# Order of a round in the delta rule's scan: preparations two rounds ahead first, then the scan's step, then the inverse

### What is the reference?

```python
gc = jnp.cumsum(blk(g), axis=-1)
diff = gc[..., :, None] - gc[..., None, :]
decay = jnp.where(incl, jnp.exp(jnp.where(incl, diff, 0.0)), 0.0)
A = jnp.where(strict, jnp.einsum('nbhid,nbhjd->nbhij', kb, kc) * decay, 0.0)
Tinv = lax.linalg.triangular_solve(A + eye, ..., unit_diagonal=True)
u = Tinv @ vb
w = Tinv @ (kb * jnp.exp(gc)[..., None])
def step(S, xs):
    v_new = ui - wi @ S
    att = jnp.einsum('bhid,bhjd->bhij', qi, ki) * di
    o = (qi * jnp.exp(gi)[..., None]) @ S + att @ v_new
    S = S * jnp.exp(gl)[..., None] + jnp.einsum('bhcd,bhce->bhde', ki * jnp.exp(gl - gi)[..., None], v_new)
```

### What does the change do?

In the round's loop of TensorE, ScalarE and VectorE the generators of `g_decay` move from behind `g_inverse` to ahead of `g_scan`. GpSimd's and SyncE's programs stay. The same edit is made three times:

```diff
             def gdn(l):
                 for s_ in range(-2, 9):
-                    parts = [g_scan(l, s_, d) for d in range(2) if 0 <= s_ < 8]
+                    parts = [g_decay(l, s_ + 2, d) for d in range(2) if s_ + 2 < 8]
+                    parts += [g_scan(l, s_, d) for d in range(2) if 0 <= s_ < 8]
                     parts += [g_inverse(l, s_ + 1, d) for d in range(2) if 0 <= s_ + 1 < 8]
-                    parts += [g_decay(l, s_ + 2, d) for d in range(2) if s_ + 2 < 8]
                     parts += [g_out(l, 2 * (s_ - 5) + i) for i in range(2) if s_ >= 5]
                     in_turn(*parts)
```

### Where does the old version spend its time?

The page is one execution under the profiler, slowest core; times in us unless marked ns, Lnnn a source line. Parts: engine busy times, 40 slices in busy tenths (PEclk is TensorE's granted clock), DMA queues, the critical chain, the costliest instruction groups (busy, mean ns, idle before and its releaser), DMA issues.

```text
span 1809.0 us, 31155 instructions; the slowest of 8 cores (1779.0 to 1809.0 us)
## 1 busy us (share of the span) xinstructions
PE 1439.3 (80%) x11348; PEld 969.5 (54%) x11348; DVE 857.9 (47%) x1615; ACT 704.3 (39%) x1314; POOL 447.4 (25%) x504
## 2 busy tenths in 40 slices
PE   0776578996799998677876767799959999968987
PEld 0543234664788887233343433346549988853433
DVE  0366121336566777223452651215556667742445
ACT  3467585442233333211133777735323332322210
POOL 0133000333535443000001330004343535420000
PEclk9998799998899999788998989999969999979999
DMA  9802643610000010654107031053000000052233
GB/s 212 114 20 33 80 55 44 83 25 13 1 3 23 25 24 6 100 70 69 25 1 125 19 65 24 3 81 40 13 12 1 25 1 24 25 87 46 48 65 116
DMA packets 92420, 83.61 MB, mean 46 GB/s; under 512 B 8048, under 2 KB 85872, under 8 KB 92272
## 3 DMA queue, kind: packets, MB, share of 16 engines
q0 software_dynamic: 65728, 58.04, 23.0%
q1 hardware_dynamic: 26544, 23.59, 4.4%
HBM read 128.90 MB, written 10.75 MB: 77 GB/s over the span
## 4 chain that ended last, share of the span: by engine, by line
PE 59%; DVE 12%; DMA 11%; issue 8%; ACT 8%; POOL 2%; DVEq 0%; ACTq 0%; POOLq 0%
PE pp L674 8%; PE pp L679 8%; PE pp L760 7%; DMA wr<-w_in 5%; ACT arena L927 4%; DVE arena L1068 4%; PE pp L418 4%; PE pp L755 3%; DMA wr<-w_mod 3%; PE pp L555 3%; PE pp L770 2%; DVE arena L1076 2%; PE pp L500 2%; PE ps L522 2%; PE ps L760 2%
## 5 line engine op out<-in xcount | busy, mean ns | idle before, releaser
L760 PE MATMUL pp<-hT,wr 128*128 128x512 bf16 x616 | 153.9, 395 | 32.5 <-DMA wr<-w_in 32.5
L927 ACT ACTIVATE arena<-pp 128x1024 bf16<-128x1024 f32 x160 | 156.7, 1022 | 51.0 <-PE pp L500 50.4
L1068 DVE TENSOR_TENSOR arena<-pp,arena 128x512 f32<-128x512 f32 (+2 forms) x141 | 87.1, 627 | 165.5 <-ACT arena L1048 145.3
L1068 DVE TENSOR_TENSOR arena<-twoI,pp 128x512 f32<-128x512 f32 x112 | 76.8, 685 | 144.1 <-PE pp L674 123.2
L1006 ACT COPY arena<-pp 128x512 f32<-128x512 f32 x80 | 46.9, 586 | 223.0 <-PE pp L679 223.0
L760 PEld LDWEIGHTS pp<-hT,wr 128*128 128x128 bf16 x616 | 61.5, 100 | 112.3 <-issue 44.7
L1550 POOL DMA_DIRECT2D wr<-w_in x32 | 28.5, 895 | 374.2 <-PE pp L755 185.0
L679 PE MATMUL pp<-arena 128*128 128x128 f32 x768 | 108.1, 284 | 12.0 <-DVE arena L1068 8.9
L1048 ACT ACTIVATE arena<-pp 128x512 f32<-128x512 f32 x77 | 46.0, 597 | 180.2 <-PE pp L760 176.5
L1068 DVE TENSOR_TENSOR arena<-arena 128x512 bf16<-128x512 f32 (+3 forms) x196 | 104.7, 552 | 18.5 <-POOL arena L1628 8.5
L522 PEld LDWEIGHTS ps<-arena 128*128 128x128 bf16 x1280 | 53.2, 100 | 106.8 <-issue 103.5
(11 more groups left out here) (306 smaller groups left out, 2837.3 us busy)
## 6 DMA issues: line engine op xcount, KB each, us to landing
wr<-w_in POOLq DMA_DIRECT2D x28, 1024.0 KB, 13.5
wm<-w_mod POOLq DMA_DIRECT2D x16, 512.0 KB, 6.1
wr<-w_br POOLq DMA_DIRECT2D x6, 1024.0 KB, 12.2
wr<-w_mod POOLq DMA_DIRECT2D x4, 1024.0 KB, 39.7
x<-xin SPq DMA_DIRECT2D x8, 512.0 KB, 17.2
wr<-w_o POOLq DMA_DIRECT2D x4, 1024.0 KB, 13.2
y<-x SPq DMA_DIRECT2D x8, 512.0 KB, 2.6
nckv<-arena SPq DMA_DIRECT2D x16, 128.0 KB, 1.7
```

The costliest lines, as they stand in the source:

```text
L760: x = pe.matmul(out=gl[:], lhsT=wgp[:, kc, (oc_ % 4) * 128:(oc_ % 4 + 1) * 128], rhs=hT[:, kc, hf * 512:(hf + 1) * 512], start=(kc == 0), ...
L927: act.activation(out=PT[idx % 2], in_=SP2.tile("S", l, idx)[:], func=AF.Exp, scale=SC).then_inc(*act_attn.up(("PT", l, idx)))
L1068: return dve.tensor_tensor(out=out, in0=in0, in1=in1, op=op)
```

### What were the times without the change?

| what | value |
|---|---|
| time, median of 3 runs | 1809.43 us |
| profiled execution, its own time | 1810.69 us |
| profiled execution, span of the slowest core (core 5) | 1809.0 us |
| spans of all cores | 1779.0 to 1809.0 us |
| busy: PE / DVE / ACT / POOL | 1439.3 / 857.9 / 704.3 / 447.4 us |
| PE busy in 600 to 650 us (scan of the first layer) | 46.75 of 50 us, granted clock 1.00 |
| DVE busy in the same stretch | 35.61 of 50 us |

### What was expected?

It took each scan round of 31 to 33 us as a ring of TensorE's inverse and VectorE's evictions. A net loss of 1.1 us in six rounds of two layers, 13 us, gave 1821 us, range 1804 to 1836.

### Did it help?

Slower: a run takes 1.1% more time than it did.

The changed kernel takes 1.0109 times the kernel before, 95% interval 1.0085 to 1.0133, so 19 to 20 us more. The two executions compared took 1827.43 and 1829.17 us, against 1809.10 to 1809.64 us (median 1809.43) in three executions of the kernel before; three more of the changed kernel (1861.10, 1925.05 and 1971.48 us) fell in a slower state of the chip, in which the cores of one die get a lower clock, and such executions stay out of every comparison and median here. The profiled execution is the one of 1829.17 us; its slowest core is core 3 with 1827.6 us.

The account below looks back on a forecast made before the run.

Parts of the forecast that it names:

- The transposes move 1.95 us back, the wait for the second one (0.27 us) goes: Round's start on TensorE: G ahead of the transposes makes N0 1.95 us later; the 0.27 us wait for the second transpose goes.
- The two subtractions delay the eviction by 1.2 us; together 1.6 us: VectorE's queue: subtractions ahead of E's eviction add 1.2 us; with 1.95 later N0, less 1.29 idle and 0.27 wait, 1.6 us.
- a round like the one at 586 us: Round in which VectorE idled 1.29 us before the eviction of E at 591.12; forecast to move that eviction by 1.6 us.
- its other kind of round: Round in which N0 is already late; its 1.54 us wait was to grow by the two subtractions, about 1.2 us.
- 0.3 us back from the early attT, k k and q k: Later in the round: qk and kk fill TensorE's gaps, attT leaves VectorE's queue ahead of E's eviction; gain 0.3 us.
- net 1.1 us a round: Loss at the round's start less the later gain: 1.1 us in each of six rounds in two layers, 13 us.
- The 1 us that the first round might win: First round of each layer: may win 1 us, as G no longer stands behind the wait for the inverse's start.
- The way to the other side: First layer: TensorE's waits for VectorE, 3.4 and 3.3 us, largely vanish; up to 13 us over both layers, so 1796 us.

### Why was the prediction right in its direction and too small?

**Main cause.** The change puts two short subtractions of the cumulated decays, which nothing was waiting for, ahead of the first eviction in each round of the inverse's product E by VectorE, and TensorE's next product X waits for that eviction. TensorE's wait ahead of X went from 3.3 us to 17.5 us over rounds 2 to 7 of the first layer (2.9 us in each). With VectorE's first part of the preparations (the subtractions and the mask additions that follow them) put back behind the inverse, and all else of the change kept, the kernel took 1808.72 us (ratio to the kernel before 0.9998, 0.9984 to 1.0011), against 1827 to 1829 us.

**What the loss is made of.** Rounds 2 to 6 of the first layer, free of start and end effects, took 158.3 us before and 168.6 us after, 10.3 us more. The kernels make a ladder (sums of the five rounds, from the timelines; held back means that GpSimd starts its products of q and k with the exponential of the cumulated decays only when VectorE has done its first evictions of E):

```
changed kernel                                          168.6
  + idle transposes that keep the clock at 2.4 GHz      165.7   clock:                2.9
  no filler, first part of preparations put back        160.1   subtractions, mask:   5.6
  + GpSimd's products of q and k held back              154.6   contention:           5.5
kernel before                                           158.3   rest of the change:  -3.7
```

2.9 + 5.6 + 5.5 - 3.7 is the 10.3 us. The second layer gives 3.7 + 6.4 + 5.5 - 4.1, 11.4 us. The shares hang on the order of the steps. The runs hold the other order as well: with GpSimd held back first, in the changed kernel, the five rounds of the first layer took 163.9 us, 4.7 us less with the clock's part in it, and putting the subtractions and mask additions back took them from there to 154.6 us, 9.3 us. So the instructions put ahead cost 5.6 us of these five rounds in one order and 9.3 us in the other, clock and contention together 8.4 or 4.7 us.

**"The transposes move 1.95 us back, the wait for the second one (0.27 us) goes."** What moves them is G, TensorE's product that opens the preparations and spreads the cumulated decays over a PSUM bank; it now stands ahead of the transposes that open the inverse. Right: the first N0, VectorE's answer to the transposes, came 2.49 us behind TensorE's first instruction of the round (590.98 less 588.49) and 0.73 us before (587.04 less 586.31), and the wait was gone in the full rounds. No run moved G alone. With G left ahead and the subtractions and mask additions put back, the kernel was as fast as before, but that is a balance: G's early start brings GpSimd's products forward beside VectorE's scalings, and the early attT (the decayed q k) and k k give time back.

**"The two subtractions delay the eviction by 1.2 us; together 1.6 us."** The order was right, and the price of the subtractions by the ladder too: 5.6 us in five rounds is 1.1 us each (more in the other order). But in a round like the one at 586 us the eviction came 2.65 us later (7.46 against 4.81 us), not 1.6.

**What was mis-sized** is that loss: the forecast moved durations of 0.6 to 0.7 us about as if they did not depend on what runs beside them. VectorE's scalings of the state now run beside GpSimd's products of q and k with the exponential of G, at 1.08 and 1.64 us. The kernel before shows the same thing in its other kind of round, at 617 us:

```profile
621.31 0.87 DVE L1068 TENSOR_TENSOR arena<-arena 128x512 f32<-128x512 f32 x1
621.59 1.61 POOL L1603 TENSOR_TENSOR scr<-arena,wm 128x512 bf16<-128x512 bf16 x1
622.10 1.64 DVE L1068 TENSOR_TENSOR wr<-wr,arena 128x512 f32<-128x512 f32 x1
```

The forecast names only the late N0 in that round. The rounds tell the two kinds apart: those two of the five that had the contention before grew by 1.3 and 1.4 us (0.9 forecast), the three that did not have it by 2.0, 2.8 and 2.9 us (1.3 forecast). With the first part put back and GpSimd held back besides, the scalings took 0.69 us and each of rounds 2 to 6 was 1.1 us shorter than with the first part put back alone. The Trainium skill, SBUF — State Buffer, "Who interferes with whom", says that a VectorE instruction with two inputs in SBUF contends with a GpSimd instruction that reads SBUF. The traces agree: scalings and mask additions (both inputs in SBUF) stretch to 1.64 and 1.65 us, while the subtractions, with one input in PSUM, keep their 0.68 us beside GpSimd.

**Left out altogether: the clock.** After waits of 2.9 us the granted clock fell to 1.2 GHz for 3.4 us, in nearly every round; the waits in the full rounds of the kernel before, up to 1.5 us, had no such effect. Forty idle transposes in the wait kept the clock at 1.00, and the seven rounds went from 234.0 to 230.4 us in the first layer and from 235.1 to 230.7 us in the second (whole time 1822.44 us against 1827 to 1829 us). The changed kernel's rows hint at it: TensorE did the same products in the two scans and was busy for 7.8 us longer.

**"0.3 us back from the early attT, k k and q k."** Too small. With the first part put back and GpSimd held back, five rounds were 3.7 us shorter than before, 0.7 us each, G's move included; one mask addition per round still took 1.65 us there. The forecast's net 1.1 us a round came out at 2.1 us in rounds 2 to 6 and at 1.5 us over all seven, since the first round won 0.4 us and the last lost 0.9. The 1 us that the first round might win came as 0.4 us in one layer and 1.1 us in the other. The time moved by 1.09% where 0.64% was forecast (1821 us), a difference that the stated range, 1804 to 1836 us, was wide enough to hold.

**The way to the other side**, by which TensorE's waits for VectorE vanish because the preparations leave early, was half right: the wait ahead of the state's product did vanish (3.4 to 0.4 us), and the kernel with the first part put back and GpSimd held back had rounds 0.7 us shorter than before. But the waits ahead of X grew.

**Not settled:** putting all of VectorE back while TensorE and ScalarE kept the new order made the kernel still slower (ratio 1.0319), with a new wait of 1.54 us ahead of the product k k, which shares a bank with the q k that VectorE had not yet read. That kernel's first layer took 243.6 us, against 223.7 us with attT left ahead; how much of the difference is that wait and how much the clock was not taken apart. Nor were the subtractions parted from the mask additions; the additions stand behind the first evictions of E (597.15 against 595.95 us), so they do not delay those.

### What carries over to other kernels?

When work is moved ahead in an in-order queue, list what now stands behind it and ask which engine waits for that; work with slack belongs behind the link of a ring of two engines, work that another engine's new order needs ahead of it, and one generator may hold both kinds (here the subtractions and attT), to be placed apart. Durations read from a trace hold for the neighbours they had: look for the same instruction at another time, beside another engine, and price the move by the longer row. On TensorE price a wait as long as those here (2.9 us) twice, once for itself and once for the slower products behind it, and look in the trace at the granted clock behind every new wait.

### What did the runs show of the hardware?

- The clock reacted to single waits. A wait of 2.85 to 2.94 us ahead of X was on the slowest cores, but for two cases, followed by a stretch of 3.4 us, at times 6.8 us, at 1.2 GHz (the cases: 2.86 us ending at 496.2 us in the changed kernel, 2.92 us ending at 1539.2 us with VectorE alone in the new order); with waits of 1.8 us in the kernel with the first part put back there was none between 468.4 and 717.6 us, and with 40 idle transposes in the long wait none in rounds 2 to 7 either. In the kernel with all of VectorE undone it also fell in rounds whose single waits were 1.5 to 2.2 us, while with GpSimd held back in the changed kernel a wait of 2.25 us (ending at 671.0 us) had no such stretch behind it.
- VectorE and GpSimd slowed each other: 1.64 us for a scaling and 1.61 us for a GpSimd product that took 0.69 and 1.15 us in the round at 586 us of the kernel before. GpSimd's spans in a profile are rough, but VectorE's delay shows in TensorE's wait.
- Instructions of 0.68 us in the wrong place of one queue moved an eight-core kernel of 1.8 ms by 1%: two per direction and round.
